# Adaptive norms: the shift moved from VectorE to ScalarE, and ScalarE's order changed

## The edit

The shift leaves VectorE's queue. ScalarE adds it as the bias of an Identity activation, which reads tf and writes hT, and which now frees the buffer of tf. In ScalarE's queue the squares of a tile stand ahead of the shifts of the tile before it, and the Ln and Exp of that tile stand behind these shifts; the last tile's shifts come last. The number of buffers is as it was. The final norm keeps the old order.

```diff
--- before.py
+++ after.py
@@ -824,6 +824,24 @@
                 n = ("rstd", l, w, ti)
                 rstd(rs_at(n, CW[ti]), bank("ss", l, w, ti), CW[ti], ("ss", l, w, ti), n)
 
+            def shift(l, w, ti):
+                for k in range(8):
+                    n = ("nt", l, w, ti, k)
+                    act.wait_ge(at(*n))
+                    e.activation(out=hT[:, k, cols(ti)], in_=tf_at(n, CW[ti]), func=AF.Identity,
+                                 bias=vecs[:, l, 0 if ti else 1, w * 3 + 1, k:k + 1]).then_inc(
+                        *up(evac_done, ("hT", l, w, ti, k), frees=[n]))
+
+            def norms(l, w, tis):
+
+                for n, ti in enumerate(tis):
+                    squares(l, w, ti)
+                    if n:
+                        shift(l, w, tis[n - 1])
+                    r = ("rstd", l, w, ti)
+                    rstd(rs_at(r, CW[ti]), bank("ss", l, w, ti), CW[ti], ("ss", l, w, ti), r)
+                shift(l, w, tis[-1])
+
             def head(what, l, j, ti, pname):
                 h = (what, l, j, ti)
                 W = CW[ti]
@@ -848,8 +866,7 @@
             for l in range(DEPTH):
                 full = full_tiles(l)
                 lo, hi = span_of(l)
-                for ti in range(5):
-                    norm(l, 0, ti)
+                norms(l, 0, list(range(5)))
                 for ti in range(5):
                     head("k", l, 0, ti, ("kp", l, ti))
                 for g in range(5):
@@ -911,8 +928,7 @@
                             e.activation(out=tb_at(n, CW[ti]), in_=bank("g", l, c, ti, i)[:, 0:CW[ti]], func=AF.Sigmoid).then_inc(
                                 *up(gate_done, n, frees=[("g", l, c, ti, i)]))
 
-                for ti in full:
-                    norm(l, 1, ti)
+                norms(l, 1, full)
                 for j in range(NFF):
                     for ti in full:
                         if j:
@@ -968,9 +984,6 @@
                     dve.wait_ge(at(*res_in(l, w, ti, k)), at("vec", l), at(*rn), free(*tfp.prior[n]))
                     e.scalar_tensor_tensor(tf_at(n, W), resid(ti, k), vecs[:, l, s, j0, k:k + 1], rs_at(rn, W), ALU.mult, ALU.mult).then_inc(
                         *up(norm_done, n, frees=[rn] if k == 7 else []))
-                    dve.wait_ge(at(*n))
-                    e.tensor_scalar(hT[:, k, cols(ti)], tf_at(n, W), vecs[:, l, s, j0 + 1, k:k + 1], None, ALU.add).then_inc(
-                        *up(norm_done, ("hT", l, w, ti, k), frees=[n]))
 
             def head(what, l, j, ti, pname, dst, dname):
                 h = (what, l, j, ti)
```

## The computation

```python
def rmsnorm(x, g):
    xf = x.astype(jnp.float32)
    y = xf * lax.rsqrt(jnp.mean(xf * xf, axis=-1, keepdims=True) + NORM_EPS)
    return (y * g.astype(jnp.float32)).astype(x.dtype)

def modulate(h, shift, scale):
    return h * (1.0 + scale[:, None, :]) + shift[:, None, :]
...
for l in range(DEPTH):
    hl = modulate(rmsnorm(lat, norm1[l]), m_lat[:, 0], m_lat[:, 1])
    zl = hl @ w_in[l]
    ...  # attention, short convolution, Fourier, pooling, gates
    lat = lat + m_lat[:, 2][:, None, :] * token_mixers(...)
    hf = modulate(rmsnorm(lat, norm2[l]), m_lat[:, 3], m_lat[:, 4])
    lat = lat + m_lat[:, 5][:, None, :] * conv_ffn(hf, ...)
    ...  # the same for the context tokens, without the last layer's output
return rmsnorm(lat, final_norm)
```

## The kernel as it stood

| | value |
|---|---|
| three executions, us | 3811.74, 3932.98, 4020.07 (median 3932.98) |
| the profiled execution, us | 3813.74, its span 3812.2 |
| spans of the 8 cores, us | 3792.9 to 3812.2 |
| TensorE busy, us | 3005.3 (79%) |
| VectorE busy, us | 2020.5 (53%) |
| ScalarE busy, us | 1387.5 (36%) |
| GpSimd busy, us | 411.6 (11%) |
| VectorE, slice x gain x root (L969) | 128 of 745 ns (512 wide), 24 of 478 ns (256 wide) |
| VectorE, plus shift (L972) | 152, median 486 ns |
| ScalarE, squares (L813) | 160 of 614 ns (512 wide), 24 of 416 ns (256 wide) |

### Profiler output for the unedited kernel

One profiled execution on the slowest core, in us unless ns is written; L12 is line 12 of the kernel. 1 busy time (PEld: TensorE's weight loads), 2 busy tenths in 40 slices (PEclk: granted clock), 3 DMA queues, 4 the chain that ended last, 5 costly groups with the idle time before them and its releaser, 6 DMA issues.

```text
span 3812.2 us, 45710 instructions; the slowest of 8 cores (3792.9 to 3812.2 us)
## 1 busy us (share of the span) xinstructions
PE 3005.3 (79%) x14492; PEld 1275.4 (33%) x14492; DVE 2020.5 (53%) x2612; ACT 1387.5 (36%) x1976; POOL 411.6 (11%) x446
## 2 busy tenths in 40 slices
PE   3378677788989877798876687788899997888876
PEld 2134322223444423344432334222233332333333
DVE  0501442225656578677687304323366667777774
ACT  2321467783111142221223314788611124222224
POOL 0000110002333210000000001100133330000000
PEclk8599889999989878899897898999999998999986
DMA  8353122211011121211100341100011103111102
GB/s 194 65 130 94 37 51 44 39 24 18 18 35 19 35 50 18 34 29 28 28 13 9 83 138 31 29 1 1 1 35 35 35 19 61 33 34 33 29 1 89
DMA packets 56677, 161.77 MB, mean 42 GB/s; under 512 B 5888, under 2 KB 6912, under 8 KB 54912
## 3 DMA queue, kind: packets, MB, share of 16 engines
q0 software_dynamic: 26784, 95.56, 14.6%
q1 hardware_dynamic: 29664, 63.28, 5.4%
HBM read 245.98 MB, written 8.39 MB: 67 GB/s over the span
## 4 chain that ended last, share of the span: by engine, by line
PE 56%; DVE 14%; ACT 11%; DMA 9%; issue 8%; POOL 1%; DVEq 0%; ACTq 0%; SPq 0%; POOLq 0%
PE ps L566 55%; ACT mreg L903 7%; DMA ring<-wbr 3%; DMA mreg<-dftl 3%; DVE tf L969 3%; ACT pbuf L837 2%; DVE mreg L1007 2%; DVE KTt L1007 2%; DVE mreg L1010 2%; DMA ring<-wmod 2%; DMA big<-x 1%; DVE tb L981 1%; DVE tf L1064 1%; DVE latT L1080 1%; POOL tf L1155 1%
## 5 line engine op out<-in xcount | busy, mean ns | idle before, releaser
L566 PE MATMUL ps<-hT,ring 128*128 128x512 bf16 (+1 forms) x6416 | 1438.3, 381 | 79.3 <-DMA ring<-win 29.4
L566 PEld LDWEIGHTS ps<-hT,ring 128*128 128x128 bf16 x6416 | 643.1, 101 | 804.0 <-issue 156.4
L903 ACT ACTIVATE mreg<-ps 128x1024 bf16<-128x1024 f32 (+1 forms) x584 | 567.3, 1017 | 127.5 <-PE ps L566 126.2
L566 PE MATMUL ps<-big 128*128 128x512 bf16 (+1 forms) x1584 | 354.4, 388 | 185.7 <-DVE big L1114 184.1
L566 PE MATMUL ps<-mreg,VA 128*128 128x512 bf16 (+1 forms) x1168 | 357.5, 388 | 106.4 <-ACT mreg L903 98.4
L837 ACT ACTIVATE pbuf<-ps 128x512 bf16<-128x512 f32 (+1 forms) x396 | 203.2, 591 | 638.3 <-PE ps L566 542.4
L911 ACT ACTIVATE tb<-ps 128x512 bf16<-128x512 f32 (+1 forms) x288 | 165.0, 573 | 716.1 <-PE ps L566 709.8
L1080 DVE SCALAR_TENSOR_TENSOR latT<-ps,vecs,latT 128x512 f32<-128x512 f32 x512 | 341.1, 742 | 0.0
L1123 DVE SCALAR_TENSOR_TENSOR latT<-ps,vecs,latT 128x512 f32<-128x512 f32 x384 | 282.6, 750 | 55.7 <-PE ps L566 20.9
L1092 DVE TENSOR_TENSOR tf<-ps,tb 128x512 f32<-128x512 f32 (+1 forms) x216 | 143.0, 662 | 287.4 <-POOL rs L1194 102.8
L566 PEld LDWEIGHTS ps<-big 128*128 128x128 bf16 x1584 | 161.6, 104 | 378.9 <-issue 221.1
(11 more groups left out here) (82 smaller groups left out, 2357.2 us busy)
## 6 DMA issues: line engine op xcount, KB each, us to landing
mreg<-dftl SPq DMA_DIRECT2D x128, 256.0 KB, 2.9
ring<-wmod POOLq DMA_DIRECT2D x48, 512.0 KB, 10.8
ring<-win POOLq DMA_DIRECT2D x48, 512.0 KB, 6.5
ring<-wup POOLq DMA_DIRECT2D x44, 512.0 KB, 5.2
big<-wdn POOLq DMA_DIRECT2D x12, 1024.0 KB, 8.6
mreg<-rope SPq DMA_DIRECT2D x40, 256.0 KB, 2.7
big<-x SPq DMA_DIRECT2D x4, 2048.0 KB, 12.7
out<-big SPq DMA_DIRECT2D x4, 2048.0 KB, 6.8
```

What stands on the lines that cost most here:

```text
L566: ins = e.matmul(out, a, b, start=start and i == 0, stop=stop and i == n - 1)
L903: e.activation(out=mh2_at(n)[:, :, 0:W], in_=ps[:, b0:b0 + 2, 0:W], func=AF.Exp, scale=0.125).then_inc(*up(exp_done, n, frees=[("s", l, pi ...
```

## Expected

VectorE was taken to bound the norms before the change, ScalarE after it. Stage losses of about 7.6 us (three) and 4 us (one), plus 1 or 2 us behind each, made +31 us on 3813.7: 3845 us, range 3822 to 4010.

## Timing with the edit

Change in run time: +1.2%.

The changed kernel is slower: 1.0115 of the kernel before, 95% interval 1.0086 to 1.0144, some 44 us. Its four executions took 3852.66 to 3916.4 us, median 3858.11; the four of the kernel before in the same comparison took 3811.74 to 4020.07 us, median 3873.03. The medians can't be set against each other, since in some executions one half of the chip runs at a lower clock whatever the kernel; ratios here leave those executions out. The profiled execution took 3857.3 us.

The account below looks back on a forecast made before the run.

Parts of the forecast that it names:

- The mechanism: Norms: the shift leaves VectorE, saving it 0.49 us, but ScalarE works in order and can't run shifts under the squares.
- Which engine becomes the bound: Norms, one tile: ScalarE becomes the bound, with 5.4 + 5.9 + 1.3 = 12.6 us against VectorE's 10.0.
- The price of a shift: Norms, ScalarE: a shift costs what a square does, 0.61 us; with two tf buffers eight take some 5.9 us.
- The sum for the stages: Four norm stages: the three with five tiles lose about 7.6 us each, the one with four about 4.
- The last tile gives some back: End of a norm stage: the last tile's products and shifts take 6.9 us, recovering part of the loss.
- What queues behind the last shifts: After each norm stage: evacuations and key heads queue behind the last shifts and lose 1 or 2 us per stage.
- The way to no loss: Norms: handovers hide, shifts take 0.52 us each, a tile 10.9 us, the time about 3820 us; no separate chance given.
- The total: Whole kernel: +31 us, 0.8%, giving 3845 us; chance 0.90 within 2%, 0.08 slower and 0.02 faster by over 2%.

## Looking back

### Why the prediction was right on the side and too small in size

**The main cause.** The change moved the shift, 0.49 us of work a slice, from VectorE, which was the bound of the norms, to ScalarE, where it takes 0.72 us. ScalarE works its queue in order and could not do the shifts under the squares. ScalarE became the bound. A full tile (512 tokens wide) went from 10.03 us to 12.98 us, and the four norm stages grew from 189.4 to 224.2 us: 34.8 of the 44 us lost. The time came out at 1.0115 of the kernel before (1.0086 to 1.0144). Most of the stages' loss, 25.5 of 34.8 us, is ScalarE's waits in its two phases: with square and shift taken in turn, slice by slice, and nothing else changed, the stages fell to 198.7 us. With four buffers between the two engines in place of two they fell to 198.8 us and the kernel to 1.0046. The rest is not all waits: with square and shift in turn a tile took 11.29 us, and ScalarE was busy for 10.49 us of it, more than VectorE's whole 10.03 us before.

**What failed.** The mechanism was forecast and came; two terms of the sum were wrong. The cost of a shift on ScalarE was put at a square's 0.61 us and was 0.72 us, so the four stages lost 34.8 us and not 27. The cost behind the stages was put at 1 to 2 us in each of the four; it was 2.6 and 3.3 us behind two of them and nothing behind the other two.

**Which engine becomes the bound: right.** The prediction said that squares, shifts and root of a tile would follow each other on ScalarE, 5.4 + 5.9 + 1.3 us. They took 5.41, 6.28 and 1.29 us. One reading was short: of the 7.7 us that ScalarE had needed for a tile, 0.88 us were said to be waiting, but the squares hold three more waits of 0.3 us. The sum did not use it.

**The price of a shift: too low.** It was taken from a square, 0.61 us. It took 0.72 us, and since each of the two buffers goes round in product, handover, shift and handover, this made each slice slower by half of it. The bias operand is the reason: with the same activation but no bias it took 0.632 us instead of 0.722, eight of them 5.92 us, where 5.9 was predicted, and a tile 12.63 us, where 12.6 was. The Trainium skill's page "ScalarE: Activation LUTs", section "What ACT_TABLE_LOAD costs", says that each pointer operand of an activation adds about 93 ns; the trace agrees, with 90 ns. Without the bias the four stages took 6.9 us less.

**The sum for the stages: too low.** Three stages of five tiles were to lose 7.6 us each and the one of four about 4, in sum 27 us. They lost 9.94, 9.61, 9.62 and 5.61 us. The bias explains 6.9 of the 7.8 us by which the stages missed.

**The last tile gives some back: right, a little too much.** No squares of a next tile stand ahead of its shifts. Its products and shifts were put at 6.9 us and took 7.5 (1435.37 to 1442.88), against 10.0 before.

**What queues behind the last shifts: wrongly spread.** This was put at 1 to 2 us in each of the four stages. Behind the norm ahead of the input projection the key heads ended 2.6 and 3.3 us later, as ScalarE could no longer square the first head while VectorE was still at the norm. Behind the norm ahead of the feed-forward part the cost was nothing: from the last slice of hT to the end of the evacuation that the first convolution waits for it was 4.3 and 4.4 us before (the two layers) and 4.3 and 3.6 us after, since TensorE's product for the last tile comes later still: ScalarE emptied eight waiting banks in 3.56 us and then waited another 0.52 us for it. With the change in the first norms alone the key heads lost 2.2 and 3.2 us, with the change in the second norms alone nothing.

**The way to no loss: it did not happen, and would not have been one.** The strongest rival in the prediction had the handovers hide and the shifts run at ScalarE's own rate, 0.52 us each, with a tile at 10.9 us and a total of 3820 us. With four buffers the shifts did run without a gap. Eight took 4.99 us, 0.62 us each, since a shift carries the bias that the price of 0.52 us left out, and a tile took 11.60 us. The kernel was still 1.0046 of the kernel before (1.0005 to 1.0087), since ScalarE's sixteen activations and the root alone, 10.49 us in the mixed order, are more than VectorE's old 10.03 us.

**The total.** Some 31 us, 0.8%, was forecast and some 44 us, 1.15% (0.86% to 1.44%), was measured. The time of 3845 us was low against a median of 3858.11, which lies within 3822 to 4010; slower, and by less than 2%, is what came. The sum of 31 us took the lower end of its own term behind the stages, 27 + 4; the upper end gives 35. Of the 13 us between 31 and 44, the stages hold 7.8, the work behind them about 1, and some 4 us could not be placed in any stage.

### What to carry to other kernels

Before work is moved to an engine that looks idle, add up one round of that engine in its queue's order, waits included: here ScalarE was busy for 28.6 of the 49.3 us around one norm stage and had yet only 2.3 us to spare in each tile of 10.0, while the shifts needed 6.3 us. Where an engine works on two streams that each wait for another engine, interleave them item by item rather than in blocks, or give the handover more buffers; either was worth 25 us in the stages here, and neither made the change pay. And price an operation from rows with the same operands, since a per-partition bias was 90 ns on an activation of 632.

### What the runs showed of the hardware that was not expected

The bias operand of an activation costs 90 ns whether the row is 512 elements wide (722 against 632 ns) or 256 (492 against 401 ns by the shortest), so it is a fixed cost and weighs more on short rows. Activations in a row start earlier than their lengths say: two squares of 0.61 us took 1.13 us, an overlap of 0.09 us. The Trainium skill's page "ScalarE: Activation LUTs", section "What ACT_TABLE_LOAD costs", puts this overlap at about 93 ns, and the trace agrees. A wait between two activations costs more than the wait, as this overlap goes with it, and the activation behind the wait is itself some 16 ns longer: a square takes 629 against 613 ns, a shift 722 against 706 ns (medians over the cores of the changed kernel). Square and Identity without bias cost the same in the kernel without the shift: 614 and 613 ns in a row, 630 ns for both behind a wait.
